# A joined projection stage: one norm sum placed a chunk later, one output copied and squared ahead of a root

**Profile.** How to read it: one execution, slowest core, us unless ns; L and a number is a source line. 1 busy time by engine, 2 the same in 40 slices (tenths; PEclk the granted TensorE clock), 3 DMA queues, 4 the chain that set the end, 5 groups by cost and what they waited for, 6 DMA issues and landing times.

```text
span 2587.2 us, 48510 instructions
## 1 busy us (share of the span) xinstructions
PE 2455.6 (95%) x18652; PEld 2254.9 (87%) x18652; DVE 1702.3 (66%) x3278; ACT 1279.1 (49%) x2916; POOL 314.2 (12%) x341
## 2 busy tenths in 40 slices
PE   7989999999889899999999999999999999999996
PEld 5866766665669889999999999999989999999996
DVE  4545555556223677766678867777785877866666
ACT  5634444444125665444465555555645555544444
POOL 0000000000002331000023113103222401200003
PEclk9999999999899999999999999999999999999998
DMA  7022222226434122222232222223222222232221
GB/s 268 13 95 94 94 94 94 94 83 245 161 112 169 58 82 82 91 82 90 90 102 83 78 71 86 82 83 119 87 75 76 91 82 91 83 125 90 91 90 66
DMA packets 71732, 255.07 MB, mean 99 GB/s; under 512 B 7858, under 2 KB 15410, under 8 KB 64594
## 3 DMA queue, kind: packets, MB, share of 16 engines
q1 hardware_dynamic: 71074, 251.83, 28.6%
q10 hardware_dynamic: 432, 0.15, 0.0%
HBM read 244.88 MB, written 7.07 MB: 97 GB/s over the span
## 4 chain that ended last, share of the span: by engine, by line
PE 52%; DVE 10%; ACT 3%; issue 3%; POOL 2%; DMA 0%; POOLq 0%; ACTq 0%; DVEq 0%
PE psum L2553 10%; PE psum L2552 10%; PE psum L2551 10%; PE psum L2526 5%; PE psum L2528 5%; PE psum L2527 5%; DVE t_conv L2383 3%; DVE t_w_lo L2365 2%; DVE t_y L2415 1%; PE psum L2506 1%; PE psum L2504 1%; PE psum L2505 1%; PE psum L2079 1%; POOL t_stat L2005 1%; DVE t_scaled L1846 1%
## 5 line engine op out<-in xcount | busy, mean ns | idle before, releaser
L2551 PE MATMUL psum<-t_h,t_w_hi 128*128 128x272 f32 x2816 | 816.4, 290 | 3.2 <-DVE t_w_lo L2365 3.2
L2553 PE MATMUL psum<-t_h,t_w_lo 128*128 128x272 f32 x2816 | 812.9, 289 | 0.0
L2552 PE MATMUL psum<-t_h,t_w_hi 128*128 128x272 f32 x2816 | 811.8, 288 | 0.0
L2551 PEld LDWEIGHTS psum<-t_h,t_w_hi 128*128 128x128 f32 x2816 | 531.3, 189 | 4.6 <-DVE t_w_lo L2365 3.4
L2552 PEld LDWEIGHTS psum<-t_h,t_w_hi 128*128 128x128 f32 x2816 | 531.7, 189 | 1.1
L2553 PEld LDWEIGHTS psum<-t_h,t_w_lo 128*128 128x128 f32 x2816 | 531.6, 189 | 0.0
L2383 DVE SCALAR_TENSOR_TENSOR t_conv<-t_u,t_taps,t_conv 128x272 f32<-128x272 f32 (+2 forms) x528 | 339.9, 644 | 152.3 <-ACT t_conv L2287 146.1
L2526 PE MATMUL psum<-t_g_hi,t_w_hi 128*128 128x272 f32 x1408 | 409.9, 291 | 26.6 <-DVE t_w_lo L2365 16.5
L2415 DVE TENSOR_TENSOR t_y<-psum,t_y 128x272 f32<-128x272 f32 x640 | 279.8, 438 | 199.9 <-PE psum L2528 195.7
L2527 PE MATMUL psum<-t_g_lo,t_w_hi 128*128 128x272 f32 x1408 | 405.0, 288 | 0.0
L2528 PE MATMUL psum<-t_g_hi,t_w_lo 128*128 128x272 f32 x1408 | 404.5, 287 | 0.0
(11 more groups left out here) (211 smaller groups left out, 3520.8 us busy)
## 6 DMA issues: line engine op xcount, KB each, us to landing
t_raw<-in_ffn_w SPq DMA_DIRECT2D x264, 512.0 KB, 3.4
late_w<-in_ada_late SPq DMA_DIRECT2D x40, 1024.0 KB, 4.8
cache<-in_cache SPq DMA_DIRECT2D x64, 320.0 KB, 4.8
t_raw<-in_wo SPq DMA_DIRECT2D x16, 512.0 KB, 3.4
ada_w<-in_ada_w SPq DMA_DIRECT2D x6, 1024.0 KB, 7.5
x<-in_x SPq DMA_DIRECT2D x2, 2176.0 KB, 10.9
proj_raw<-in_proj_w SPq DMA_DIRECT2D x8, 448.0 KB, 5.0
out_x_out<-x SPq DMA_DIRECT2D x3, 1088.0 KB, 7.3
```

The costliest lines, as they stand in the source:

```text
L2551: pe.matmul(bank, t.w_hi[s][:, o], hi, start=kt == 0, stop=False)
L2552: pe.matmul(bank, t.w_hi[s][:, o], lo, start=False, stop=False)
L2553: last = pe.matmul(bank, t.w_lo[s][:, o], hi, start=False, stop=kt == KT - 1)
```

**Starting point.**

| what | value |
|---|---|
| time, median of 3 runs | 2587.83 us (2586.87 to 2588.07) |
| the profiled execution, its own time | 2589.02 us |
| its span | 2587.2 us |
| mean granted TensorE clock | 0.983 |
| TensorE (PE) busy | 2455.6 us (95%) |
| VectorE (DVE) busy | 1702.3 us (66%) |
| ScalarE (ACT) busy | 1279.1 us (49%) |
| last product of the stage starts | 133.76 us |
| first copy of the next stage starts on VectorE | 138.25 us |

**Computes.**

```python
def rms_norm(x, g):
    xf = x.astype(jnp.float32)
    y = xf * lax.rsqrt(jnp.mean(xf * xf, axis=-1, keepdims=True) + EPS)
    return (y * g.astype(jnp.float32)).astype(x.dtype)

def modulate(x, g, shift, scale):
    return rms_norm(x, g) * (1 + scale[:, None, :]) + shift[:, None, :]

def mla_project(h, pos, w_dq, q_norm, w_uq, w_dkv, kv_norm, w_uk):
    B, T, _ = h.shape
    cq = rms_norm(h @ w_dq, q_norm)                  # 1024 -> 512
    ...
    kv = h @ w_dkv                                   # 1024 -> 256 + 32
    ckv = rms_norm(kv[..., :KV_LORA], kv_norm)
    kr = rope(kv[..., KV_LORA:], pos)
    return q_lat, q_rope, ckv, kr
```

**Patch.** The input norm's sum for chunk 2 is made ahead of the first unit of the second tile of chunk 1, in place of the sixth unit of the last tile of chunk 0: 27 products later. In chunk 2, ScalarE's copy of the sixth unit and its squares of the key latents stand ahead of the query root in place of behind it; VectorE adds those squares ahead of the query scaling; TensorE sums them ahead of the seventh tile of the last unit in place of the sixth.

```diff
@@ ScalarE
             evacuate(4, 2)
-            q_root_of(2)
             evacuate(5, 2)
             kv_squares(2)
+            q_root_of(2)
             cq_hi_chunk(2)
             kv_root_of(2)
@@ VectorE
             kv_chunk(1)
             cq_lo_chunk(1)
+            kv_norm.dve_adds(dve, 2)
             q_chunk(2)
-            kv_norm.dve_adds(dve, 2)
             cq_lo_chunk(2)
             turn_keys(2)
             kv_chunk(2)
@@ TensorE, side
                 (0, 5, 3): lambda: x_sum(1),
-                (0, 7, 5): lambda: x_sum(2),
+                (1, 1, 0): lambda: x_sum(2),
...
                 (2, 4, 5): lambda: q_sum(2),
-                (2, 5, 6): lambda: kv_sum(2),
+                (2, 6, 6): lambda: kv_sum(2),
```

**After the run.** Run time stayed within half a per cent, up by 0.15%.

The changed kernel takes 2591.6 us (median of 22 runs, 2589.67 to 2594.42); the kernel before took 2588.19 us beside it (22 runs, 2583.8 to 2591.46). The ratio is 1.0015, 95% interval 1.0009 to 1.0021: 3.4 us slower, between 2.3 and 5.4.

The account below looks back on a forecast made before the run. The prediction took the first stage to be bound by the serial chain ending in VectorE's last scaling, not by products. 2587.8 + 2.4 + 2.3 gave about 2592.4 us; allowing for smaller clock loss, it predicted 2592.2 us, range 2588.6 to 2594.0.

Parts of the forecast that it names:

- The stage ends with VectorE's last scaling, at the end of a serial chain, and not with TensorE.: End of the joined first stage: VectorE's scaling of the keys' latents at 136.19 us decides, not TensorE's end at 134 us.
- The root starts 3.0 us later, less 0.7 us of slack: +2.3 us.: Chunk 2's end: query root at 127.9 us in place of 124.90, serial chain behind it, 0.7 us slack, plus 2.3 us.
- The 4.35 us wait for the third chunk's squares goes, about 1 us of waiting for the key turn remains.: TensorE, input norm's sum 27 products later: works through the 4.35 us wait; some 1 us for the key turn remains.
- TensorE gains 4.9 us over the second chunk, stands idle from 97.8 to 103.2 us, and the third chunk pays for the low clock: +2.4 us.: Chunk two into three: TensorE's gain ends in idling until ScalarE empties banks; low clock then adds 2.5 us, less 0.1.
- The mechanism of that step: Third chunk's start: after idling for ScalarE's bank copies, TensorE's 5.5 us at low clock do about 3.0 us of work.
- The rival in the prediction: Chunk two into three: split chain follows TensorE, 4.9 us carries over and outweighs 2.3 us: 2585.2 us; no separate chance given.
- The sum: Whole kernel: 2587.8 + 2.4 + 2.3 = about 2592.4 us, with 2592.2 us predicted.
- a smaller loss of clock: Allowance in the whole-kernel forecast for less low-clock loss; without any loss, 2590 us.

**Why the prediction was right in its size and wrong in one step.**

The measured outcome is 2591.6 us against 2588.19, 3.4 us slower; the forecast was 2592.2 us, in a range of 2588.6 to 2594.0. The main cause is the second move, which puts the copy and the squares of the sixth unit ahead of the last query root: the root then waits for that unit's product and starts 2.93 us later behind its sum. With this move alone the kernel took 2590.82 us against 2587.91 (+0.5 to +5.2 us), and the stage's last instruction came 2.2 us later. With the first move alone, the input norm's sum 27 products later, it took 2587.36 us. The distances below are counted from the first scaling of the second chunk, which nothing had changed yet.

- *The stage ends with VectorE's last scaling, at the end of a serial chain, and not with TensorE.* Right. TensorE's last product came 2.45 us earlier after the change (72.61 us behind that first scaling against 75.06) while the last scaling came 2.41 us later (79.90 against 77.49).
- *The root starts 3.0 us later, less 0.7 us of slack: +2.3 us.* Right: 2.93 us later, 0.75 us of slack, +2.2 us. With TensorE's sum moved alone, and the root where it was, the stage didn't lengthen: root to last scaling took 10.58 us against 11.29, and the time was 2587.05 us. The slack itself hangs on the clock of TensorE's last products: in both kernels that kept the root's place and ran them at 1.00, it was gone (10.58 us). Where an execution ends the stage like that, the second move costs an estimated 2.9 us (3.72 - 0.78) and not 2.2; how often that happens isn't shown.
- *The 4.35 us wait for the third chunk's squares goes, about 1 us of waiting for the key turn remains.* Right in size: 0.76 us for the key turn remained, and 0.33 us for the first bank.
- *TensorE gains 4.9 us over the second chunk, stands idle from 97.8 to 103.2 us, and the third chunk pays for the low clock: +2.4 us.* This step failed. TensorE kept its lead of 5 us for 14 us only. At the key sum of chunk 0, at 83 us, it waited 4.46 us for the side bank, until ScalarE's logarithm of the query sum had read it at 87.46 us. The prediction followed the products' inputs and the banks of the seven units, and passed over the eighth bank. Its wait had been hidden in the kernel before, where the logarithm ended at 87.10 us and TensorE came at 87.51. The slow clock that follows a wait came too, 0.69 over 5.5 us, but in place of the old one and not on top of it. TensorE reached the third chunk without standing idle. So the term was +0.2 to +0.3 us at the third query sum and not +2.4: with the first move alone the kernel took 2587.36 us against 2587.91 (ratio 0.9988 to 1.0006).
- *The mechanism of that step.* It exists, but not in this kernel. With the first move and the key sum of chunk 0 moved 39 products later too, TensorE ended the second chunk 5.3 us earlier, stood idle for 5.40 us until ScalarE emptied the first bank, and the first stretch of the third chunk took 1.85 us longer at a clock of 0.62. The forecast had 2.5 us for that; 5.5 us at its clock of 0.50 would even be 2.75. The time was 2589.48 us, +1.6 us and not clear of noise. The rival in the prediction, that the chain of splits follows TensorE, fell with it: ScalarE's copies started 43.7 us behind the second chunk's first scaling there, and 44.1 before.
- *The sum.* The terms came to +4.7 us (2587.8 + 2.4 + 2.3 is 2592.5, put down as 2592.4), the trace has +2.4 at the stage's end, the medians +3.4 with an interval of 2.3 to 5.4. That the forecast lay 0.6 us from the measured median is luck: one of its terms was 2.1 us too large. What hid this is that the medians show 1 us more than the trace, that 0.2 us had been taken off for a smaller loss of clock, and that the kernel before measured 0.4 us more beside the changed one than the 2587.83 us from which the forecast started. What makes up the 1 us between trace and medians is open; it is within the interval, and single profiles scatter by more.

The Trainium skill, "Perfetto Trace Analysis", section "Optimization Strategies", advises in general to keep the matmul engine as busy as possible and to speed up what blocks it. This case's trace disagrees with it as a guide to the end of this stage: the second move cut TensorE's wait at the last key sum from 2.20 to 0.50 us, and the stage ended later. There the last product is followed by 4.02 us before and 9.04 us after in which only ScalarE and VectorE work or the barrier is passed.

**What to carry to other kernels.**

Before a wait is moved, list every wait that the freed engine meets next, those that show 0 us too. Here a bank that had been read 0.4 us before the engine arrived took 4.46 us of its 5 us lead, and the slow stretch behind that wait the rest. And where a stage ends in a serial chain of small operations, its first link, here a root ready to start at 124.90 us, must not be put behind an operation that still waits for a product; shortening the busiest engine's wait there brought nothing here, as its end released nothing that the chain was waiting for.

**What the runs showed of the hardware.**

The same wait of TensorE was followed by different clocks. The wait for the third chunk's squares was 4.35 us before and 4.32 us in the kernel in which only the last key sum's place was moved, with nothing changed ahead of it. The 5.5 us behind it ran at 0.50 in one and at 0.69 in the other, and the third query sum came 0.69 us earlier in the second. Its window there:

```profile
67.10:72.60 5.50, 5.43 (x21) 5.28 (x22) 2.55 (x6) 3.64 (x5) 0.00 (x0) 0.69 0.01 3
```

After the wait of 2.20 us at the last key sum the clock averaged 0.58 over the products left in the kernel before, 0.54 with the first move alone, and 1.00 with the first move and chunk 0's key sum later too (its wait at the last key sum was 2.20 us as well). The three windows in this order:

```profile
131.00:134.30 3.30, 3.23 (x11) 2.63 (x11) 1.53 (x2) 3.14 (x4) 0.00 (x0) 0.58 0.00 0
```

```profile
131.60:135.30 3.70, 3.68 (x11) 2.97 (x11) 1.49 (x1) 3.04 (x4) 0.00 (x0) 0.54 0.00 0
```

```profile
131.90:134.30 2.40, 2.09 (x11) 1.70 (x11) 1.48 (x1) 2.33 (x3) 0.00 (x0) 1.00 0.00 0
```

So how long a slow stretch lasts, and whether one comes, differed between profiles on instructions that nothing had changed, and a difference of under 1 us in one profile of such a stage can't be put down to the program. The Trainium skill, "TensorE: Matmul & The Clock Gate", section "What's actually happening", names two levels, 1.2 GHz when cold and 2.4 GHz when warm; the products agree, with starts 0.32 us apart at 0.50 and 0.17 us at 1.00 for 384 columns.
